# Square root and Silu taken off ScalarE's tables: power on GpSimd and Tanh in their place, in a streaming encoder layer

## The edit

Silu(x) is computed as 0.5 x (1 + tanh(x/2)): a Tanh on ScalarE, a scalar_tensor_tensor on VectorE that makes (tanh + 1) x, and the factor 0.5 in the product that follows, which becomes a scalar_tensor_tensor too. In GLA the Silu moves from the projection's eviction, which becomes a copy alternating between ScalarE and VectorE, to the end of the chunk. The square root and reciprocal of the norms become one power of -0.5 on GpSimd. (`pin_tables` does nothing; the debugging stops are not taken.)

```diff
+        epsT = sb("epsT", [128, 1], F32)
+        mhalf = sb("mhalf", [128, 4], F32)
...
+        G(lambda: nc.gpsimd.memset(epsT[:, :], EPS), wr=[B_gen])
+        G(lambda: nc.gpsimd.memset(mhalf[:, :], -0.5), wr=[B_gen])
...
         def rstd_from(ssap, nsub, np_, denom, key_in):
...
-            A(lambda: nc.scalar.activation(out=sd[0:np_, 0:nsub], in_=ms[0:np_, 0:nsub], func=AF.Sqrt),
-              rd=[B_st["ms"]], wr=[B_st["sd"]])
-            V(lambda: nc.vector.reciprocal(out=rstd[0:np_, 0:nsub], in_=sd[0:np_, 0:nsub]),
-              rd=[B_st["sd"]], wr=[B_st["rstd"]])
+            G(lambda: nc.gpsimd.tensor_tensor(out=rstd[0:np_, 0:nsub], in0=ms[0:np_, 0:nsub],
+                                              in1=mhalf[0:np_, 0:nsub], op=ALU.pow),
+              rd=[B_st["ms"]] + CONST, wr=[B_st["rstd"]])
...
-            A(lambda: nc.scalar.activation(out=osd[0:np_, :], in_=oms[0:np_, :], func=AF.Sqrt),
-              rd=[B_st["oms"]], wr=[B_st["osd"]])
-            V(lambda: nc.vector.reciprocal(out=orstd[0:np_, :], in_=osd[0:np_, :]), rd=[B_st["osd"]],
-              wr=[B_st["orstd"]])
+            G(lambda: nc.gpsimd.tensor_tensor(out=orstd[0:np_, :], in0=oms[0:np_, :], in1=mhalf[0:np_, 0:4], op=ALU.pow),
+              rd=[B_st["oms"]] + CONST, wr=[B_st["orstd"]])
             for h in range(4):
                 mb = [B_mi[s][8 + 2 * h], B_mi[s][9 + 2 * h]]
                 msl = mix_in[0:np_, s, 1024 + h * 256:1024 + (h + 1) * 256]
+                tq = junk[0:np_, :].bitcast(F32)
+                A(lambda: nc.scalar.activation(out=tq, in_=msl, func=AF.Tanh, scale=0.5), rd=mb, wr=[B_junk])
+                V(lambda: nc.vector.scalar_tensor_tensor(out=msl, in0=tq, scalar=1.0, in1=msl,
+                                                         op0=ALU.add, op1=ALU.mult),
+                  rd=[B_junk] + mb, wr=mb)
                 V(lambda: nc.vector.scalar_tensor_tensor(out=o_sb[0:np_, h, :], in0=o_sb[0:np_, h, :],
                                                          scalar=orstd[0:np_, h:h + 1], in1=ggla[0:np_, :],
                                                          op0=ALU.mult, op1=ALU.mult),
                   rd=[B_osb[h], B_st["orstd"]] + CONST, wr=[B_osb[h]])
-                V(lambda: nc.vector.tensor_tensor(out=msl, in0=msl, in1=o_sb[0:np_, h, :], op=ALU.mult),
+                V(lambda: nc.vector.scalar_tensor_tensor(out=msl, in0=msl, scalar=0.5, in1=o_sb[0:np_, h, :],
+                                                         op0=ALU.mult, op1=ALU.mult),
                   rd=[B_osb[h]] + mb, wr=mb)
...
             def rg_block(j, s):
...
-                A(lambda: nc.scalar.activation(out=mix_in[0:np_, s, 1024 + j * 512:1024 + (j + 1) * 512],
-                                               in_=ps[0:np_, :], func=AF.Silu),
-                  rd=[pb], wr=B_mi[s][8 + 4 * j:12 + 4 * j])
+                copy_av(mix_in[0:np_, s, 1024 + j * 512:1024 + (j + 1) * 512], ps[0:np_, :], [pb],
+                        B_mi[s][8 + 4 * j:12 + 4 * j])
...
-                    A(lambda: nc.scalar.activation(out=sgv, in_=ccv, func=AF.Silu), rd=[B_cc[bs]], wr=[B_sg[bs]])
-                    V(lambda: nc.vector.tensor_tensor(out=actb[:, j, 0:ntok], in0=psv[:, 0:ntok], in1=sgb[bs][:, 0:ntok],
-                                                      op=ALU.mult), rd=[pbv, B_sg[bs]], wr=[B_act[j]])
+                    A(lambda: nc.scalar.activation(out=sgv, in_=ccv, func=AF.Tanh, scale=0.5), rd=[B_cc[bs]], wr=[B_sg[bs]])
+                    V(lambda: nc.vector.scalar_tensor_tensor(out=ccv, in0=sgv, scalar=1.0, in1=ccv,
+                                                             op0=ALU.add, op1=ALU.mult),
+                      rd=[B_sg[bs], B_cc[bs]], wr=[B_cc[bs]])
+                    V(lambda: nc.vector.scalar_tensor_tensor(out=actb[:, j, 0:ntok], in0=ccb[bs][:, 0:ntok], scalar=0.5,
+                                                             in1=psv[:, 0:ntok], op0=ALU.mult, op1=ALU.mult),
+                      rd=[pbv, B_cc[bs]], wr=[B_act[j]])
```

More of the change, by code:

```diff
@@ L461, in next_slab, with pin_tables @@
             return slabs[n % NSLOT], B_slab[n % NSLOT]
+        LNEXP = "natural_log_exp_and_others"
+        def pin_tables():
+            pass
         def rstd_from(ssap, nsub, np_, denom, key_in):
@@ L830, in run_tile, with dbg_dump @@
             emit_kv = (prompt and ti >= NTILE - 2) or (not prompt)
+            def dbg_dump(ph):
+                for s in range(nsub):
+                    dst = yp[b, ti * TT + s * 128: ti * TT + (s + 1) * 128, :] if prompt else ys[:, :]
+                    if ph < 4:
+                        K.dma(K.act, c_y[s], dst, mix_in[0:np_, s, :], rd=WA)
+                    else:
+                        K.dma(K.act, c_y[s], dst, xv[0:np_, s, :], rd=[B_x[s]])
             for s in range(nsub):
@@ L840, in run_tile @@
             if dbg_stop == 0:
-                return
+                return dbg_dump(0)
             kv_i = 0
@@ L908, in run_tile @@
             if dbg_stop == 1:
-                return
+                return dbg_dump(1)
             rg = {"slab": None}
@@ L929, in run_tile @@
             if dbg_stop == 2:
-                return
+                return dbg_dump(2)
             if prompt:
@@ L947, in run_tile @@
             if dbg_stop == 3:
-                return
+                return dbg_dump(3)
             if dbg_stop is not None and 2 < dbg_stop < 3:
-                return
+                return dbg_dump(3)
             if dbg_stop == 3.5:
-                return
+                return dbg_dump(3.5)
             for kc in range(NKC):
@@ L974, in run_tile @@
             if dbg_stop == 4:
-                return
+                return dbg_dump(4)
             norm_transpose(nsub, np_, gpre2)
@@ L980, in run_tile @@
             if dbg_stop == 5:
-                return
+                return dbg_dump(5)
             nseq, L = (1, 256) if prompt else (4, 16)
@@ L1023, in run_tile @@
                       rd=[B_gs[bs], B_cc[bs]] + CONST, wr=[B_cc[bs]])
-                    A(lambda: nc.scalar.activation(out=sgv, in_=ccv, func=AF.Silu), rd=[B_cc[bs]], wr=[B_sg[bs]])
-                    V(lambda: nc.vector.tensor_tensor(out=actb[:, j, 0:ntok], in0=psv[:, 0:ntok], in1=sgb[bs][:, 0:ntok],
-                                                      op=ALU.mult), rd=[pbv, B_sg[bs]], wr=[B_act[j]])
+                    A(lambda: nc.scalar.activation(out=sgv, in_=ccv, func=AF.Tanh, scale=0.5), rd=[B_cc[bs]], wr=[B_sg[bs]])
[5 more added lines that the diff above has]
+                      rd=[pbv, B_cc[bs]], wr=[B_act[j]])
+            pin_tables()
             if (prompt and ti == NTILE - 1) or not prompt:
@@ L1040, in run_tile @@
             if dbg_stop == 6:
-                return
+                return dbg_dump(6)
             load_gpost(d_gpost2)
```

## The program it belongs to

```python
def rms_norm(x, g):
    xf = x.astype(jnp.float32)
    y = xf * lax.rsqrt(jnp.mean(xf * xf, axis=-1, keepdims=True) + EPS)
    return (y * g.astype(jnp.float32)).astype(x.dtype)

def conv_ffn(x, conv_prev, g_pre, w_up, w_conv, b_conv, w_down, g_post):
    T = x.shape[1]
    h = rms_norm(x, g_pre)
    gate, val = jnp.split(h @ w_up, 2, axis=-1)
    ext = jnp.concatenate([conv_prev.astype(gate.dtype), gate], axis=1)
    conv = b_conv + sum(ext[:, i:i + T] * w_conv[i] for i in range(CONV_W))
    y = (jax.nn.silu(conv) * val) @ w_down
    return rms_norm(y, g_post), ext[:, T:]

# encoder_layer, cut
    h = rms_norm(x, g_mix_pre)
    q_a, k_a, v_a, q_g, k_g, v_g, r_g, a_lo = split_in_proj(h @ w_in)
...
    o_att = att_fn(q_a, k_a, v_a).reshape(B, T, ATT_WIDTH)
    log_a = jax.nn.log_sigmoid((a_lo @ w_gate_up + b_gate).astype(jnp.float32)) / GATE_TAU
...
    o_gla = rms_norm(o_gla, g_gla).reshape(B, T, GLA_V_WIDTH).astype(x.dtype) * jax.nn.silu(r_g)
    mix = jnp.concatenate([o_att, o_gla], axis=-1) @ w_o
    x = x + rms_norm(mix, g_mix_post)
    f, conv_state = conv_ffn(x, conv_prev, g_ffn_pre, w_up, w_conv, b_conv, w_down, g_ffn_post)
    return x + f, k_a, v_a, s_gla, conv_state
```

## Baseline

| | |
|---|---|
| time, median of 3 | 10027.36 us (9989.26 to 10356.36) |
| the profiled execution's own time | 9295.08 us |
| span in the profile, slowest core | 9294.0 us (cores 9261.7 to 9294.0) |
| TensorE matmul busy | 6700.9 us (72%) |
| VectorE busy | 2922.6 us (31%) |
| ScalarE busy | 1998.3 us (22%) |
| GpSimd busy | 84.2 us (1%) |
| chain that ended last | PE 65%, issue 13%, DMA 7%, DVE 7%, ACT 5% |
| mean granted TensorE clock | 0.837 of full speed |

### Profiler output for the unedited kernel

The page is one execution under the profiler, slowest core; times in us unless marked ns, Lnnn a source line. Parts: engine busy times, 40 slices in busy tenths (PEclk is TensorE's granted clock), DMA queues, the critical chain, the costliest instruction groups (busy, mean ns, idle before and its releaser), DMA issues.

```text
span 9294.0 us, 128816 instructions; the slowest of 8 cores (9261.7 to 9294.0 us)
## 1 busy us (share of the span) xinstructions
PE 6700.9 (72%) x46363; PEld 4634.8 (50%) x46685; DVE 2922.6 (31%) x7751; ACT 1998.3 (22%) x4405; POOL 84.2 (1%) x85
## 2 busy tenths in 40 slices
PE   2333147879696969788787878787879696978635
PEld 1123124647474747464655546464647474747324
DVE  0112103333242424251424243333334242425123
ACT  0110003131222222221313131313131322222111
POOL 0000000000000000000000000000000000000000
PEclk6666678989797989889898989898989797989856
DMA  9999994848484858567574848484848474757738
GB/s 153 152 148 179 144 198 177 301 161 295 177 280 176 283 177 281 203 241 249 204 265 175 283 168 283 172 284 171 301 159 299 181 278 176 274 193 254 247 120 289
DMA packets 309320, 2033.03 MB, mean 219 GB/s; under 512 B 21036, under 2 KB 173948, under 8 KB 182936
## 3 DMA queue, kind: packets, MB, share of 16 engines
q1 hardware_dynamic: 146992, 1875.50, 58.0%
q0 software_dynamic: 148656, 102.85, 10.6%
q10 hardware_dynamic: 13048, 46.41, 1.3%
HBM read 2081.13 MB, written 149.17 MB: 240 GB/s over the span
## 4 chain that ended last, share of the span: by engine, by line
PE 65%; issue 13%; DMA 7%; DVE 7%; ACT 5%; another core or an unknown queue 2%; POOL 1%; DVEq 0%; ACTq 0%; SPq 0%; POOLq 0%
PE ps L497 30%; PE ps L505 15%; PE ps L1052 13%; PE ps L485 2%; DMA sb_slab<-wup_b 1%; DVE sb_Xr L531 1%; DMA sb_Xr<-xp 1%; PE ps L956 1%; DMA yp<-sb_Xr 1%; PE ps L546 1%; DMA sb_slab<-wdn_b 1%; ACT sb_Nr L474 1%; ACT L582 1%; DVE sb_Nr L479 1%
## 5 line engine op out<-in xcount | busy, mean ns | idle before, releaser
L497 PE MATMUL ps<-sb_actT,sb_slab 128*128 128x256 bf16 (+1 forms) x28288 | 3008.4, 271 | 590.7 <-DMA sb_slab<-wup_b 440.3
L497 PEld LDWEIGHTS ps<-sb_actT,sb_slab 128*128 128x128 bf16 x28288 | 2689.9, 100 | 904.2 <-issue 597.3
L505 PE MATMUL ps<-sb_slab,sb_actT 128*128 128x512 bf16 (+1 forms) x6444 | 1512.6, 395 | 159.9 <-DMA sb_slab<-win_b 132.9
L1052 PE MATMUL ps<-sb_slab,sb_Wr 128*128 128x512 bf16 (+1 forms) x5680 | 1265.1, 382 | 210.2 <-DMA sb_slab<-wdn_b 198.5
L505 PEld LDWEIGHTS ps<-sb_slab,sb_actT 128*128 128x128 bf16 (+1 forms) x6624 | 677.0, 103 | 974.1 <-issue 277.6
L1052 PEld LDWEIGHTS ps<-sb_slab,sb_Wr 128*128 128x128 bf16 (+1 forms) x5808 | 574.0, 99 | 898.4 <-issue 231.4
L521 DVE TENSOR_TENSOR sb_Nr<-ps,sb_gpost 128x512 f32<-128x512 f32 (+1 forms) x264 | 182.4, 691 | 1745.7 <-PE ps L1052 1237.0
L485 PE MATMUL ps<-sb_identf,sb_Nr 128*128 128x128 f32 (+1 forms) x1056 | 195.4, 363 | 667.0 <-DVE sb_Nr L479 667.0
L1024 ACT ACTIVATE sb_Wr<-sb_Wr 128x256 f32<-128x256 f32 (+1 forms) x748 | 304.5, 407 | 1444.2 <-DVE sb_Wr L1021 1444.0
L485 PEld LDWEIGHTS ps<-sb_identf,sb_Nr 128*128 128x128 f32 (+1 forms) x1056 | 179.8, 194 | 690.8 <-issue 690.7
L1009 ACT COPY sb_Wr<-ps 128x256 f32<-128x256 f32 (+1 forms) x748 | 271.7, 363 | 966.3 <-PE ps L497 913.4
(11 more groups left out here) (167 smaller groups left out, 3959.5 us busy)
## 6 DMA issues: line engine op xcount, KB each, us to landing
sb_slab<-wup_b SPq DMA_DIRECT2D x374, 2048.0 KB, 8.8
sb_slab<-win_b SPq DMA_DIRECT2D x204, 2048.0 KB, 9.2
sb_slab<-wdn_b SPq DMA_DIRECT2D x136, 2048.0 KB, 9.7
sb_slab<-wo_b SPq DMA_DIRECT2D x68, 2048.0 KB, 8.4
sb_slab<-wdn_b SPq DMA_DIRECT2D x68, 1536.0 KB, 9.9
sb_Xr<-xp SPq DMA_DIRECT2D x64, 1024.0 KB, 7.1
wup_b<-w_up POOLq DMA_DIRECT2D x44, 1024.0 KB, 73.9
sb_gpost<-gpost SPq DMA_DIRECT2D x34, 1024.0 KB, 12.0
```

The source lines that it names most:

```text
L497: P(lambda: nc.tensor.matmul(ps[0:ncol, 0:ntok], lhsT=slab[:, kc, c0:c0 + ncol], rhs=actT[:, kc, 0:ntok], start=(kc == 0), stop=(kc == NKC ...
L505: P(lambda: nc.tensor.matmul(ps[0:np_, 0:512], lhsT=actT[:, kc, s * np_:(s + 1) * np_], rhs=slab[:, kc, :], start=(kc == 0), stop=(kc == N ...
L1052: P(lambda: nc.tensor.matmul(ps[0:np_, 0:512], lhsT=actb[:, fc, s * np_:(s + 1) * np_], rhs=slab[:, kc, :], start=(fc == 0), stop=(fc == N ...
```

## Forecast, written ahead of the run

The prediction took the serial VectorE and ScalarE cycle, 4.12 us a block, to bound the up-projection. About +240 us there and about -140 us elsewhere made +100 us on timed runs of 10027 us: 10110 us predicted, likely 9880 to 10300 us.

## Measured

New time over old: 1.0161, so slower.

The change makes the kernel slower by 1.6%: the ratio to the kernel before is 1.0161, with a 95% interval of 1.0142 to 1.018. The median of all 9 executions after is 9754.58 us (9445.21 to 10238.06) and that of the 10 before 9533.55 us (9288.99 to 10362.69). In some executions of either kernel the cores of a die run at a lower granted clock and take longer; the ratio and the figures of the experiments leave them out. The profiled execution took 9448.06 us against 9295.08 before, 153 us more.

The account below looks back on a forecast made before the run.

Parts of the forecast that it names:

- the up-projection's cycle has no slack: Up-projection: VectorE and ScalarE's serial cycle grows from 3.47 to 4.12 us a block, the stage from 154 to 168 us.
- TensorE's run-ahead of four blocks: Up-projection: eight PSUM banks, two a block, let TensorE run at most four blocks ahead and leave after about 40 cycles.
- this counts in all 17 tiles, 240 us: Up-projection: the longer cycle costs 14 to 15 us a tile, about +240 us in 17 tiles.
- attention gains 10 us a tile from the table loads: Attention: Silu among exponentials costs a load before and one behind; a plain copy costs neither, saving about 10 us a tile.
- the last norm 1.3 us: Last norm of a tile: 1.3 us a tile go there.
- GLA loses 2.5 us: Gated linear attention: the second output gate's longer VectorE work, net of loads saved, costs 2.5 us a tile.
- the power on GpSimd costs as much as square root and reciprocal: Norms: the power's price, which no row shows, was taken as equal to that of square root and reciprocal.
- The sum: Whole kernel: about +240 us from the up-projection and about -140 us from the other terms give +100 us.
- within 2%: Whole kernel: outcome within 2% of the time before, chance 0.60; faster by over 2% 0.12, slower by over 2% 0.28.
- The level: Whole kernel: 10110 us, likely between 9880 and 10300 us, with timed runs at 10027 us against 9295 us profiled.
- The strongest way to the other side: Up-projection: if TensorE's block takes over 3.8 us, run-ahead hides the cycle; about 9890 us; no chance of its own given.

## Afterwards

### Why the prediction was wrong, and what of it was right

The main cause of the loss is the serial cycle of VectorE and ScalarE in the up-projection, 44 blocks in each tile, beside TensorE's matmuls. Tanh needs one more VectorE operation behind it, the cycle of a block grows from 3.47 to 4.09 us, TensorE needs 3.49 us, and the stage grows from 153.76 to 168.76 us in a tile. With Silu put back in that stage alone the kernel's cores took 9206 us in the median, against 9433 us with the whole change and 9274 us before; with the same instructions, but the two operations behind Tanh issued a block later, 9201 us. The prediction had this cost. What it lacked is the wait of the first power in GpSimd's queue, about 40 us, and it took a wrong base for the level.

**That the up-projection's cycle has no slack, and that it costs 14 to 15 us a tile.** Right. A cycle of 4.12 us was forecast and 4.09 us measured, 168 us of stage and 168.76 us measured. TensorE's run-ahead of four blocks, by its eight PSUM banks, did soften it: 44 blocks at 4.09 us would be 180 us.

**That this counts in all 17 tiles, 240 us.** One tile too many. The sample tile takes 588.6 us against 590.0 us: its chain is one of slab loads, most of them 10 to 16 us each. The 16 prompt tiles all pay, the first too: its up-projection takes 168.9 us with the change and 153.9 us with Silu put back there alone. 16 x 15.0 us are the 240 us of the forecast, which 17 tiles of 14 to 15 us had given.

**That attention gains 10 us a tile from the table loads, the last norm 1.3 us, and that GLA loses 2.5 us.** Attention and GLA right in sign and near in size: in one tile attention went from 46.47 to 34.06 us and GLA from 55.11 to 57.41 us. The 1.3 us of the last norm do not show: the time from a tile's second norm to the next tile's first grew by 15.3 us, of which the up-projection has 15.0. From a tile's first norm to its second the 15 tiles went from 225.5 to 216.8 us in the mean (cores 0 and 2), and from the second to the next tile's first from 262.6 to 277.9 us. With Silu put back in the up-projection, all the rest of the change gains 8.4 us a tile, where 9 us had been forecast; the 15 tiles behind the first have it, 126 us, and no run isolates it in the first.

**That the power on GpSimd costs as much as square root and reciprocal, and so drops out of the sum.** This is the step that failed. As a duration it nearly holds: the power takes 0.69 us for 128x2, and from the sum of squares to the use of the result it is 1.01 us where it was 0.74 (medians of 8 cores). But the power is also a new entry in GpSimd's queue, and in that queue the issues of the weight conversion stand first, one after another until 933 us. The first power runs at 937.20 us, though its input is there at 28 us, and TensorE does nothing until 940 us. With square roots in the first tile alone, the kernel's cores took 9392.5 us, 41 us less than with the whole change, and the second tile started at 1379.5 us instead of 1416.2, 37 us earlier. So the wait in the queue costs about 40 us, a term that the sum put at nothing; it and the first tile's 15 us of up-projection are the 53 us by which the second tile starts later. That a head start of 900 us was worth only about 40 is because the first tile was starved by the conversion before: TensorE was busy for 352 us of its first 1200 (core 0), its up-projection took 511 us, and with the late start it takes one tile at full pace instead.

**The sum.** +240 - 140 = +100 us was the sum; the forecast of 10110 us is 83 us above 10027.36, a ratio of 1.008; measured is 1.0161, inside the "within 2%" that had been given 0.60. By the tiles, +240 us for the cycle in 16 tiles, -126 us in 15 tiles and about +40 us for the queue make +154 us; the span of the slowest core grew by 153. That the cycle's 240 us come out exactly is luck: one tile too many, each priced a little too low. What the sum is off by is the queue, and 14 us of gain that do not show in the first tile and the sample tile.

**The level, 10110 us with a range from 9880 us.** Wrong, and for another reason than the sum. It was built on 10027.36 us, the median of three executions, as if that were the kernel's own time. The profiled execution of the same kernel stood beside it at 9295.08 us, and further executions of it go down to 9288.99 us. The median after is 9754.58 us, below the range. With the profiled 9295 us as its base the same sum gives 9395 us, where the profiled execution after is 9448.06 us.

**The strongest way to the other side, that TensorE's block takes over 3.8 us in the timed runs and hides the cycle.** It did not decide the ratio, and in the profiled executions TensorE's block takes 3.49 us. Whether it holds at a lower clock is open: no such execution of the kernel before was traced.

### What to carry to other kernels

Before an operation is added behind an activation, follow the hand-overs of one whole iteration from engine to engine and compare the sum with TensorE's time for it, not with each engine's busy share: VectorE was busy 31% of the span here, and 0.6 us more in a block still stopped TensorE. If the cycle is too long, issue the part behind the wait one iteration later; with unchanged instructions that gave back all 15 us a tile. And when work moves to an engine whose busy share is 1%, look at what its queue already holds and waits for, above all at the start: here DMA issues held an operation of less than 1 us for 900 us, and the kernel lost about 40 us by it.

### What the runs showed of the hardware that was not expected

A scalar_tensor_tensor of 128x256 whose scalar is a number in the instruction takes less time than one whose scalar is read per partition. From the lines of the kernel after, each shape by itself:

```profile
L1040 DVE SCALAR_TENSOR_TENSOR sb_Wr<-sb_Wr,sb_convw 128x256 f32<-128x256 f32 x704 | 341.3, 485 | 83.2 <-DVE sb_Wr L1037 3.3
...
L1044 DVE SCALAR_TENSOR_TENSOR sb_Wr<-sb_Wr 128x256 f32<-128x256 f32 x704 | 299.1, 425 | 528.9 <-ACT sb_Wr L1043 528.9
```

485 ns against 425 ns. In the output gate of GLA, where both kinds multiply twice, it is 478 ns (L814) against 425 ns (L818). So the last product cost nothing over the tensor_tensor that it replaced (410 ns and 413 ns, over all shapes), and the added operation 0.54 us from start to start instead of 0.59; the hand-over from Tanh took 0.08 us more than that from Silu, and the cycle came out at 4.09 us instead of 4.12.

The power on GpSimd took 692 ns in the mean for 128x2 and 1008 ns for 128x4.

A table load took 1283 ns, and the next activation started 11 to 12 ns behind its recorded end (66 loads on core 2; the load at 5017.91, Ln at 5019.20 us). The activation before that load ended at 5017.83 us, so that the change of set took 1.37 us between the two. The Trainium skill, "ScalarE: Activation LUTs", section "What ACT_TABLE_LOAD costs", gives 1283 ns and a drain of about 1380 ns more for each change of set; the first figure agrees, and no run here shows the second: the trace's 1.37 us leave no room for it.

The mean granted clock of TensorE rose from 0.837 to 0.893 of full speed with the change while the kernel became slower. Most of the rise is no clock at all. Windows of the kernel before (core 0), and then of the kernel after (core 2), from 50 to 100 us, TensorE idle in both:

```profile
50.00:100.00 50.00, 0.00 (x0) 0.00 (x0) 0.00 (x0) 0.00 (x0) 0.00 (x0) 0.50 0.95 105
```

```profile
50.00:100.00 50.00, 0.00 (x0) 0.00 (x0) 0.00 (x0) 0.00 (x0) 0.00 (x0) 1.00 0.98 106
```

Before, TensorE had done its first 32 transposes and fallen idle, and the records give 0.50, the level of 1.2 GHz. In the kernel after TensorE does nothing before 940 us, and the trace has no clock record before 945.8 us (core 2); in the kernel before the first stands at 37.2 us. The view and the mean count time without a record as 1.00. From 1500 to 9000 us the two kernels (core 2) have 0.88 and 0.89. So the mean of a span says nothing of speed where TensorE starts late.
